# Projection: the roped queries and key of a tile turned by one DMA into one array of 640 columns

## The chip, the cores and the metric

The program runs on the eight cores of one Trainium2 chip. Each core computes one of the eight batch entries, with the same instructions; the cores exchange nothing. The time of an execution is the device time, in microseconds, of the slowest core. The profile is that of one execution, on the slowest of its cores.

## The reference

One layer of an encoder block: a windowed attention branch and a state-space branch from one projection, a gated merge, and a SwiGLU block. x is 4096 rows of 1024 columns a core.

```
h = rmsnorm(x, norm1_g);  proj = h @ w_in
q, k, v, u, g_attn, g_ssm = split(proj)          # 512, 128, 128, 512, 1024, 1024 columns
q, k = partial_rope(q), partial_rope(k)          # first 16 of each head's 64 columns
attn = windowed_gqa(q, k, v, sink)               # 8 query heads, 2 key heads, |i-j| <= 128
ssm  = bidirectional_s5(u, ...)
x = x + (sigmoid(g_attn) * (attn @ w_attn_branch) + sigmoid(g_ssm) * (ssm @ w_ssm_branch)) @ w_out
y = rmsnorm_final(x + SwiGLU(rmsnorm(x)))
```

For the scores, queries and keys must lie with the 64 columns of a head on the partitions, while the projection leaves them with the 128 rows of a tile on the partitions: each tile of 128 x 512 queries and 128 x 128 keys is turned.

## The kernel before

The five engine programs are written out one after another, each with its own order, and meet at semaphores. The stages are the projection, the attention (with the making of the scan's tables), the scan (with the gates), the merge and the feed-forward block.

The projection goes over 32 tiles of 128 rows; eight tiles are a block. SyncE loads x (load_x, four buffers of 512 KB). ScalarE takes the sum of squares (norm_act), VectorE scales to bf16 (norm_dve, line 328), TensorE transposes the tile in eight pieces (tr, norm_pe, line 335), VectorE copies it into hT (evac, line 340). TensorE then makes q, k and v of the tile (qkv, lines 408 and 410) into one of two pairs of PSUM banks. VectorE ropes (rope, lines 1056 to 1061) and ScalarE copies the rest of q and k beside it (line 803) and v (line 805): roped q and k of tile i stand in qkm[i % 2], 640 columns of bf16. TensorE turns them in five transposes into PSUM bank 5 (qk_tr, lines 421 and 422), VectorE copies the four of q to QT (qt, line 1072) and ScalarE the one of k to KT (kt, line 809). From tile 9 on each tile also has one or two u tiles of the block before it (u_tile, line 436, eight matmuls each; u_tiles gives the list by tile; the tiles 8, 16 and 24 have none or only the transposes 10 and 11 of the block before, line 449), copied out by ScalarE (lines 816, 820) and VectorE (lines 1079, 1083).

VectorE's order within tile i is: evac(i + 1), rope(i), qt(i - 1), norm_dve(i + 3), its u tiles, and at some tiles a piece of the table coefficients (pre0 to pre8). ScalarE's is: norm_act(i + 3), at tiles 9, 12 and 14 a piece of the tables with two table loads each, rope(i), kt(i - 1), its u tiles. TensorE's is: tr(i + 1), qkv(i), qk_tr(i - 1), the u tiles. qkv(i) waits for the rope of tile i - 2, and tr(i + 1) for the hT copy of tile i.

SyncE's queue has load_x(t) in turn, each waiting until the norm of tile t - 4 has read its buffer. Behind load 9 stand the loads of B1, B2 and CT2 (512, 512 and 256 KB), behind load 28 that of CT1, which waits for the table piece pre7 of tile 22. hT of a block is stored to memory by one transfer of 2 MB (spill_h, line 1656), behind the loads 12, 20 and 28 and at the end. Behind the last spill the keys of the second head are copied from KT to a second array, KZ[1] (line 1680 of the program, 512 KB within SBUF); GpSimd then clears the half of KT that held them (line 1522), and the first scores (line 476) wait for that. GpSimd loads the weights of the projection at the start and two pieces of 2 MB of the gate weights once all tiles of x are transposed.

SyncE also issues the only transposing DMAs of the kernel, in the feed-forward stage:

```
SP.dma_start_transpose(out=h2T[n % 2][:, :, sub * 128:(sub + 1) * 128], in_=xn0).then_inc(h2_in, 16)
```

That is line 1774, 128 x 1024 bf16 each.

Of the kernel before, what the change touches and what calls it, by code (L numbers as in the profile page):

```python
# [37 lines left out]
def build():  # L38
# [32 lines left out]
    with st:  # L71
# [4 lines left out]
        def sem(name):  # L76
            return st.enter_context(nc.semaphore(name))
# [63 lines left out]
        hTb = [view(R1, [8, 1024]), view(R1 + 16384, [8, 1024])]  # L141
        QT = view(R2, [NT, 512])
        KT = view(R2 + 32768, [L])
        Vx = view(R2 + 40960, [NT, 2, 66])
# [28 lines left out]
        attnT = view(R1, [4, L])  # L173
        KZ = [KT, view(R1, [L])]
        Pt = [[view(R4 + (b * 3 + d) * 1024, [512]) for d in range(3)] for b in range(2)]
# [87 lines left out]
        qkv_done, rope_prod, rope_dve, rope_act = sem("qkv_done"), sem("rope_prod"), sem("rope_dve"), sem("rope_act")  # L263
        qktr_done, QT_done, KT_done = sem("qktr_done"), sem("QT_done"), sem("KT_done")
        u_done, ucm_act, ucm_dve = sem("u_done"), sem("ucm_act"), sem("ucm_dve")
# [121 lines left out]
        def pe_proj():  # L387
# [24 lines left out]

            def qk_tr(i):
                pp, pQ = i % 2, bankb(5)
                PE.wait_ge(rope_dve, i + 1)
                PE.wait_ge(rope_act, i + 1)
                if i >= 1:
                    PE.wait_ge(QT_done, i)
                    PE.wait_ge(KT_done, i)
                for j in range(4):  # L420
                    PE.transpose(pQ[:, j * 128:(j + 1) * 128], qkm[pp][:, j * 128:(j + 1) * 128], ident_b)
                PE.transpose(pQ[:, 512:640], qkm[pp][:, 512:640], ident_b).then_inc(qktr_done, 1)

            def u_tile(blk, j):
                hb = hTb[blk % 2]
                if j < 8:
                    m, pu = blk * 4 + j // 2, bank(6 + j % 2)
                    if j < 2:
                        if blk >= 1:
                            PE.wait_ge(X_dve if j else X_act, 2 * blk)  # L430
                    else:
                        PE.wait_ge(ucm_dve if j % 2 else ucm_act, m)
                    if blk == 0 and j == 0:
                        PE.wait_ge(wu_in, 128)
                    for k in range(8):
                        ins = PE.matmul(pu, lhsT=hb[:, k, j:1024:8], rhs=wA[:, k, 768:1280], start=k == 0, stop=k == 7)  # L436
                    ins.then_inc(u_done, 1)
                else:
                    g4, pX = j - 8, bankb(X_bank(blk, j))
                    PE.wait_ge(ucm_act, 4 * (blk + 1))  # L440
                    PE.wait_ge(ucm_dve, 4 * (blk + 1))
                    if g4 >= 2 and blk < 3:
                        PE.wait_ge(X_dve if j % 2 else X_act, 2 * blk + 1)
                    if g4 == 2 and blk == 3:
                        PE.wait_ge(QT_done, NT)
                        PE.wait_ge(KT_done, NT)
                    for gi in range(8):
                        g = g4 * 8 + gi
                        ins = PE.transpose(pX[:, gi * 128:(gi + 1) * 128], Ucm[:, g].rearrange("p s h -> p (s h)"), ident_b)
                    ins.then_inc(utr_done, 1)  # L450
# [3 lines left out]
            for i in range(NT):  # L454
                if 1 <= i < NT - 1:
                    tr(i + 1)
                qkv(i)
                if i >= 1:
                    qk_tr(i - 1)
                for blk, j in u_tiles(i):  # L460
                    u_tile(blk, j)
            qk_tr(NT - 1)
            u_tile(2, 10)
# [4 lines left out]
        def pe_attn():  # L468
            def scores(it):
                n, kvh = its[it]  # L470
                for d in taps(n):
                    q = score_no[it, d]
                    pS = bank(q % 3)
                    if q >= 3:
                        PE.wait_ge(P_done, q - 2)
                    ins = PE.matmul(pS, lhsT=KZ[kvh][:, (n + d) * 128:(n + d + 1) * 128], rhs=QT[:, n, :],  # L476
                                    start=True, stop=d == 0)
                    if d != 0:
                        ins = PE.matmul(pS, lhsT=ident_b, rhs=maskb[:, 0 if d < 0 else 1, :], start=False, stop=True)  # L479
                    ins.then_inc(score_done, 1)  # L480
# [63 lines left out]

            PE.wait_ge(QT_done, NT)
            PE.wait_ge(KT_done, NT)
            PE.wait_ge(cb2_in, 16)
# [251 lines left out]
        def act_proj():  # L799
# [6 lines left out]

            def kt(i):
                A.wait_ge(QT_done, i + 1)
                A.copy(out=KT[:, i * 128:(i + 1) * 128], in_=bankb(5)[:, 512:640]).then_inc(KT_done, 1)

            def u_tile(blk, j):
# [36 lines left out]
            for i in range(NT):  # L848
# [8 lines left out]
                rope(i)  # L857
                if i >= 1:
                    kt(i - 1)
                for blk, j in u_tiles(i):  # L860
                    if j % 2 == 0:
                        u_tile(blk, j)
            kt(NT - 1)
            A.preload_act_table_set("exp_and_others")
# [5 lines left out]
        def act_attn():  # L870
# [20 lines left out]

            A.wait_ge(QT_done, NT)
            A.wait_ge(u_done, 32)
# [153 lines left out]
        def dve_proj():  # L1047
            def rope(i):
# [4 lines left out]
                if i >= 2:  # L1053
                    DV.wait_ge(qktr_done, i - 1)

# [7 lines left out]
            def evac(i):  # L1063
# [4 lines left out]
                norm_evac(i, tr_bank(i), hTb[blk % 2][:, :, s8 * 128:(s8 + 1) * 128], gT[0])  # L1068

            def qt(i):  # L1070
                DV.wait_ge(qktr_done, i + 1)
                DV.tensor_copy(out=QT[:, i, :], in_=bankb(5)[:, 0:512]).then_inc(QT_done, 1)

# [124 lines left out]
            for i in range(NT):  # L1198
# [4 lines left out]
                rope(i)  # L1203
                if i >= 1:
                    qt(i - 1)
                if i + 3 < NT:
# [20 lines left out]
                if i == 24:  # L1227
                    pre8()
            qt(NT - 1)
            u_tile(2, 11)  # L1230
# [28 lines left out]
        def dve_attn():  # L1259
# [58 lines left out]
            DV.wait_ge(utr_done, 16)  # L1318
            DV.wait_ge(qktr_done, NT)
            DV.wait_ge(hT_out[0], 32)  # L1320
# [181 lines left out]
        def pool_program():  # L1502
# [15 lines left out]
            PL.wait_ge(hT_out[0], 32)  # L1518
            PL.memset(KZ[1][0:64, :], 0.0).then_inc(kz_set, 1)
            PL.wait_ge(k1_in, 16)  # L1520
            PL.wait_ge(kz_set, 1)
            PL.memset(KZ[0][64:128, :], 0.0).then_inc(k0_set, 1)
            PL.wait_ge(k0_set, 1)
# [114 lines left out]
        def sp_program():  # L1638
# [15 lines left out]
            def spill_h(blk):  # L1654
                SP.wait_ge(hT_done, 8 * (blk + 1))
                SP.dma_start(out=hT_d[blk], in_=hTb[blk % 2]).then_inc(hT_out[blk % 2], 16)

            for t in range(NT):
                if t == 2:
                    SP.wait_ge(wA_in[0], 64)  # L1660
# [13 lines left out]
                if t >= 12 and t % 8 == 4:  # L1674
                    spill_h((t - 12) // 8)
            spill_h(3)
            SP.wait_ge(KT_done, NT)
            SP.wait_ge(u_done, 24)
            SP.wait_ge(hT_out[0], 32)
            SP.dma_start(out=KZ[1][64:128, :], in_=KT[64:128, :]).then_inc(k1_in, 16)  # L1680

# [204 lines left out]
```

## Time and profile before

| | |
|---|---|
| median of 3 runs | 1876.46 us |
| lowest and highest of them | 1875.04 and 2205.79 us |
| the profiled execution | 1877.79 us |
| its span on the slowest core (core 7) | 1876.7 us |
| spans of all cores | 1864.7 to 1876.7 us |
| busy of the span: TensorE, VectorE, ScalarE, GpSimd | 1790.7, 843.6, 674.8, 450.4 us |

A span runs from the first to the last instruction of the core. Busy times are sums of instruction durations of an engine; overlapping pieces of pipelined matmuls are counted once. PE stands for TensorE, DVE for VectorE, ACT for ScalarE, POOL for GpSimd, SPq for SyncE's sequencer, which issues transfers; the time of an issue there is not that of its transfer. "To landing" is the time from the issue to the last byte's semaphore.

### The profile page before, as it was taken

To read this page: it belongs to the slowest core of one execution; us is meant where nothing else is said; L and a number is where in the kernel's file an instruction comes from. 1 tells how busy PE (TensorE), PEld (TensorE's weight loads), DVE (VectorE), ACT (ScalarE), POOL (GpSimd) and SP (SyncE) were. 2 spreads that over 40 slices of the span, in tenths; PEclk is the share of its full clock that TensorE was granted. 3 is DMA by queue.
4 is the path that set the end of the run, shared out by engine and by line. 5 is a ranking of instruction groups with operands and counts; after the bars stand their busy time and mean duration, and the time that the engine had idled before them with its cause. 6 is when DMAs were issued, how large, how long until landed. Compare 5 with 4: busy or idle time off the path is not lost.

```text
span 1876.7 us, 30747 instructions; the slowest of 8 cores (1864.7 to 1876.7 us)
## 1 busy us (share of the span) xinstructions
PE 1790.7 (95%) x10120; PEld 901.6 (48%) x10120; DVE 843.6 (45%) x1415; ACT 674.8 (36%) x1252; POOL 450.4 (24%) x465
## 2 busy tenths in 40 slices
PE   6999888799999989999999999999999999999998
PEld 3666455445555544444444444444444444444443
DVE  5786588636666616565732222222322222222222
ACT  4754589767787760001012121211212112121111
POOL 2001688636455514242420000000000000000000
PEclk9999899999999999999999999999999999999999
DMA  9635333685445469999798131212303022130101
GB/s 239 189 115 127 65 117 98 166 186 169 146 148 168 134 147 279 255 245 275 217 190 160 65 92 37 93 34 79 79 34 101 23 98 60 46 104 25 75 1 56
DMA packets 128796, 231.62 MB, mean 123 GB/s; under 512 B 51976, under 2 KB 87364, under 8 KB 121924
## 3 DMA queue, kind: packets, MB, share of 16 engines
q1 hardware_dynamic: 90724, 160.94, 27.7%
q0 software_dynamic: 24768, 28.88, 10.9%
q10 hardware_dynamic: 13152, 39.85, 5.7%
q8 instruction: 87, 1.43, 0.3%
q14 instruction: 65, 0.53, 0.1%
HBM read 174.59 MB, written 76.01 MB: 134 GB/s over the span
## 4 chain that ended last, share of the span: by engine, by line
PE 85%; DMA 4%; issue 3%; DVE 2%; ACT 2%; SPq 2%; POOL 2%; DVEq 0%; ACTq 0%; POOLq 0%
PE psum L787 16%; PE psum L770 16%; PE psum L775 16%; PE psum L596 9%; PE psum L707 6%; PE psum L721 6%; PE psum L436 3%; PE psum L408 2%; PE psum L693 2%; PE psum L476 2%; PE psum L613 1%; PE psum L410 1%; DMA tabs<-arena 1%; SPq L354 1%; DMA arena<-kps 1%
## 5 line engine op out<-in xcount | busy, mean ns | idle before, releaser
L770 PE MATMUL psum<-arena 128*128 128x512 bf16 x1408 | 332.6, 379 | 1.9 <-DVE arena L1436 1.3
L775 PE MATMUL psum<-arena 128*128 128x512 bf16 x1408 | 332.6, 379 | 0.0
L1477 DVE TENSOR_TENSOR arena<-psum,arena 128x512 bf16<-128x512 f32 x176 | 121.7, 691 | 430.1 <-PE psum L775 417.6
L787 PE MATMUL psum<-arena 128*128 128x512 bf16 x1408 | 305.2, 379 | 0.0
L1029 ACT ACTIVATE arena<-psum 128x512 f32<-128x512 f32 x176 | 104.7, 596 | 434.0 <-PE psum L770 434.0
L596 PE MATMUL psum<-arena 128*128 128x512 bf16 x1024 | 232.7, 380 | 9.9 <-ACT arena L937 9.7
L770 PEld LDWEIGHTS psum<-arena 128*128 128x128 bf16 x1408 | 137.6, 98 | 168.7 <-issue 3.2
L787 PEld LDWEIGHTS psum<-arena 128*128 128x128 bf16 x1408 | 137.8, 98 | 166.1
L775 PEld LDWEIGHTS psum<-arena 128*128 128x128 bf16 x1408 | 137.8, 98 | 166.1
L1592 POOL TENSOR_SCALAR arena<-arena 128x1 f32<-128x1 f32 x64 | 12.2, 190 | 851.7 <-ACT arena L1037 516.7
L596 PEld LDWEIGHTS psum<-arena 128*128 128x128 bf16 x1024 | 99.3, 98 | 119.7 <-issue 13.6
L1037 ACT ACTIVATE arena<-arena 128x1024 bf16<-128x1024 f32 x32 | 33.8, 1057 | 291.7 <-DVE arena L1487 291.7
L1487 DVE TENSOR_TENSOR arena<-psum,arena 128x512 f32<-128x512 f32 x64 | 44.3, 692 | 169.2 <-PE psum L787 169.2
L1610 POOL TENSOR_TENSOR arena<-arena 128x512 bf16<-128x512 f32 x64 | 82.6, 1292 | 151.5 <-DVE arena L1421 151.3
L707 PE MATMUL psum<-arena 128*128 128x512 bf16 x512 | 112.5, 379 | 1.8 <-DVE arena L1411 1.8
L721 PE MATMUL psum<-arena 128*128 128x512 bf16 x512 | 112.0, 379 | 1.7 <-POOL arena L1610 1.7
L878 ACT ACTIVATE arena<-psum 128x512 bf16<-128x512 f32 x188 | 100.1, 637 | 19.0 <-PE psum L479 19.0
L1261 DVE TENSOR_TENSOR arena<-arena 128x512 bf16<-128x512 f32 (+1 forms) x80 | 88.9, 1111 | 17.9 <-DMA tabs<-arena 8.8
L1421 DVE TENSOR_TENSOR arena<-psum,arena 128x512 f32<-128x512 f32 x128 | 87.4, 690 | 21.1 <-PE psum L707 20.1
L408 PE MATMUL psum<-arena 128*128 128x512 bf16 x256 | 87.6, 387 | 7.9 <-DMA arena<-w_in 7.4
L937 ACT ACTIVATE arena<-psum 128x512 f32<-128x512 f32 x128 | 75.9, 594 | 41.4 <-PE psum L596 34.0
L1538 POOL TENSOR_TENSOR arena<-arena 128x512 f32<-128x512 f32 x64 | 87.2, 1370 | 1.8 <-DVE arena L1261 1.8
(150 smaller groups left out, 2209.0 us busy)
## 6 DMA issues: line engine op xcount, KB each, us to landing
arena<-x SPq DMA_DIRECT2D x64, 512.0 KB, 7.4
arena<-x2s SPq DMA_DIRECT2D x64, 512.0 KB, 4.4
tabs<-arena SPq DMA_DIRECT2D x16, 1024.0 KB, 4.1
arena<-tabs SPq DMA_DIRECT2D x32, 512.0 KB
sgs<-arena ACTq DMA_DIRECT2D x16, 1024.0 KB, 6.2
arena<-sgs SPq DMA_DIRECT2D x16, 1024.0 KB, 11.2
x2s<-arena ACTq DMA_DIRECT2D x32, 512.0 KB, 8.7
y<-arena SPq DMA_DIRECT2D x32, 512.0 KB, 2.6
```

The costliest lines, as they stand in the source:

```text
L408: PE.matmul(pq, lhsT=lhs, rhs=wA[:, k, 0:512].rearrange("p (a j d) -> p j a d", a=2, j=4), start=k == 0, stop=k == 7)
L596: ins = PE.matmul(gate_bank(q), lhsT=wgc[m // 4][:, k, (m % 4) * 128:(m % 4 + 1) * 128], rhs=hTg[n % 2][:, k, :], start=k == 0, stop=k == 7)
L707: ins = PE.matmul(bank((6, 7, 0, 1)[q % 4]), lhsT=wbr[:, ki, mo * 128:(mo + 1) * 128], rhs=src[:, ki, cs], start=ki == 0, stop=ki == 3)
L721: ins = PE.matmul(bank(4 + half), lhsT=mgT[:, k, sub * 128:(sub + 1) * 128], rhs=wout[:, k, half * 512:(half + 1) * 512], start=k == 0, st ...
L770: ins = PE.matmul(bank(mo % 2), lhsT=wfg[mo // 4][:, k, ms], rhs=hh[:, k, :], start=k == 0, stop=k == 7)
L775: ins = PE.matmul(bank(2 + mo % 2), lhsT=wfu[mo // 4][:, k, ms], rhs=hh[:, k, :], start=k == 0, stop=k == 7)
L787: ins = PE.matmul(bank(4 + half), lhsT=aT[:, mo, sub * 128:(sub + 1) * 128], rhs=wfd[mo // 4][:, mo % 4, half * 512:(half + 1) * 512], sta ...
L878: A.activation(out=Pt[it % 2][d + 1], in_=bank(q % 3), func=AF.Exp, scale=0.125).then_inc(P_done, 1)
L1029: A.activation(out=sgf[mo % 2], in_=bank(mo % 2), func=AF.Silu).then_inc(sgf_done, 1)
L1261: return DV.tensor_tensor(out=out, in0=in0, in1=in1, op=op)
L1421: DV.tensor_tensor(out=t12[q % 4], in0=bank((6, 7, 0, 1)[q % 4]), in1=sgi[n % 2][br][:, mo, :], op=ALU.mult).then_inc(t12_done, 1)
L1477: DV.tensor_tensor(out=aT[:, mo, :], in0=bank(2 + mo % 2), in1=sgf[mo % 2], op=ALU.mult).then_inc(aT_done, 1)
```

## The change

One transposing DMA per tile, issued by SyncE (turn_qk), takes the five blocks of 128 columns of qkm to one array QK of 32 tiles of 640 columns. qk_tr, qt and kt go, and with them their semaphores; qkm[i % 2] is written again when the turn of tile i - 2 has landed (qk_in). turn_qk(t - 7) stands ahead of load_x(t) on SyncE's queue; the last seven stand behind the loads, with the last spill behind turn 29. The scores read QK; the copy of the second head's keys reads 128 of each 640 columns, and the clearing writes the same columns. The waits of TensorE, ScalarE, VectorE and SyncE for the old semaphores are replaced by waits for qk_in and the rope semaphores.

```diff
...
-        QT = view(R2, [NT, 512])
-        KT = view(R2 + 32768, [L])
+        QK = view(R2, [NT, 640])
...
-        KZ = [KT, view(R1, [L])]
+        KZ1 = view(R1, [NT, 128])
+
+        def key_tile(kvh, t):
+            return KZ1[:, t, :] if kvh else QK[:, t, 512:640]
+
...
-        qktr_done, QT_done, KT_done = sem("qktr_done"), sem("QT_done"), sem("KT_done")
+        qk_in = [sem("qk_in%d" % k) for k in range(2)]
...
-            def qk_tr(i):
-                pp, pQ = i % 2, bankb(5)
-                PE.wait_ge(rope_dve, i + 1)
-                PE.wait_ge(rope_act, i + 1)
-                if i >= 1:
-                    PE.wait_ge(QT_done, i)
-                    PE.wait_ge(KT_done, i)
-                for j in range(4):
-                    PE.transpose(pQ[:, j * 128:(j + 1) * 128], qkm[pp][:, j * 128:(j + 1) * 128], ident_b)
-                PE.transpose(pQ[:, 512:640], qkm[pp][:, 512:640], ident_b).then_inc(qktr_done, 1)
...
-                    if g4 == 2 and blk == 3:
-                        PE.wait_ge(QT_done, NT)
-                        PE.wait_ge(KT_done, NT)
+                    if g4 == 3 and blk == 3:
+                        PE.wait_ge(rope_dve, NT)
+                        PE.wait_ge(rope_act, NT)
...
-                if i >= 1:
-                    qk_tr(i - 1)
-            qk_tr(NT - 1)
...
-                    ins = PE.matmul(pS, lhsT=KZ[kvh][:, (n + d) * 128:(n + d + 1) * 128], rhs=QT[:, n, :],
+                    ins = PE.matmul(pS, lhsT=key_tile(kvh, n + d), rhs=QK[:, n, 0:512],
...
-            PE.wait_ge(QT_done, NT)
-            PE.wait_ge(KT_done, NT)
+            for k in range(2):
+                PE.wait_ge(qk_in[k], 16 * 16)
+            PE.wait_ge(rope_dve, NT)
+            PE.wait_ge(rope_act, NT)
...
-            def kt(i):
-                A.wait_ge(QT_done, i + 1)
-                A.copy(out=KT[:, i * 128:(i + 1) * 128], in_=bankb(5)[:, 512:640]).then_inc(KT_done, 1)
-
...
-                if i >= 1:
-                    kt(i - 1)
-            kt(NT - 1)
...
-            A.wait_ge(QT_done, NT)
...
                 if i >= 2:
-                    DV.wait_ge(qktr_done, i - 1)
+                    DV.wait_ge(qk_in[i % 2], 16 * (i // 2))
...
-            def qt(i):
-                DV.wait_ge(qktr_done, i + 1)
-                DV.tensor_copy(out=QT[:, i, :], in_=bankb(5)[:, 0:512]).then_inc(QT_done, 1)
...
-                if i >= 1:
-                    qt(i - 1)
...
-            qt(NT - 1)
...
-            DV.wait_ge(qktr_done, NT)
+            for k in range(2):
+                DV.wait_ge(qk_in[k], 16 * 16)
...
-            PL.memset(KZ[1][0:64, :], 0.0).then_inc(kz_set, 1)
+            PL.memset(KZ1[0:64], 0.0).then_inc(kz_set, 1)
             PL.wait_ge(k1_in, 16)
             PL.wait_ge(kz_set, 1)
-            PL.memset(KZ[0][64:128, :], 0.0).then_inc(k0_set, 1)
+            PL.memset(QK[64:128, :, 512:640], 0.0).then_inc(k0_set, 1)
...
+            def turn_qk(i):
+                SP.wait_ge(rope_dve, i + 1)
+                SP.wait_ge(rope_act, i + 1)
+                if i >= 2:
+                    SP.wait_ge(qk_in[i % 2], 16 * (i // 2))
+                SP.dma_start_transpose(out=QK[:, i, :].rearrange("p (j c) -> p j c", j=5), in_=qkm[i % 2]).then_inc(qk_in[i % 2], 16)
+
             for t in range(NT):
+                if t >= 7:
+                    turn_qk(t - 7)
                 if t == 2:
                     SP.wait_ge(wA_in[0], 64)
                 load_x(t)
...
-            spill_h(3)
-            SP.wait_ge(KT_done, NT)
+            for i in range(NT - 7, NT):
+                turn_qk(i)
+                if i == NT - 3:
+                    spill_h(3)
+            for k in range(2):
+                SP.wait_ge(qk_in[k], 16 * 16)
             SP.wait_ge(u_done, 24)
             SP.wait_ge(hT_out[0], 32)
-            SP.dma_start(out=KZ[1][64:128, :], in_=KT[64:128, :]).then_inc(k1_in, 16)
+            SP.dma_start(out=KZ1[64:128], in_=QK[64:128, :, 512:640]).then_inc(k1_in, 16)
```

## Rows read from the trace of the kernel before

**Rows 1.** Stretches: us, then busy of PE, PEld, DVE, ACT, POOL, PEclk, DMA, GB/s

```profile
24.00:60.00 36.00, 35.11 (x270) 23.00 (x270) 30.92 (x79) 23.91 (x60) 3.51 (x6) 0.95 1.02 286
150.00:174.00 24.00, 24.00 (x175) 16.17 (x175) 17.03 (x40) 10.96 (x28) 0.82 (x1) 1.00 0.11 31
182.00:206.00 24.00, 20.66 (x120) 12.57 (x119) 8.04 (x18) 7.42 (x11) 3.86 (x2) 0.86 0.72 120
```

**Rows 2.** Timeline of TensorE in tile 17: start, us, engine, line, operation

```profile
101.35 0.39 PE L421 MATMUL psum<-arena 128*128 128x128 bf16 x4
...
101.63 1.68 PE L436 MATMUL psum<-arena 128*128 128x512 bf16 x7
```

**Rows 3.** Timeline of VectorE: rope of tiles 3, 5, 8, 24; one qt

```profile
35.73 0.32 DVE L1056 TENSOR_TENSOR arena<-psum,arena 128x160 f32<-128x160 f32 x1
...
36.69 0.42 DVE L1072 COPY arena<-psum 128x512 bf16<-128x512 bf16 x1
...
42.48 0.32 DVE L1056 TENSOR_TENSOR arena<-psum,arena 128x160 f32<-128x160 f32 x1
...
53.01 0.33 DVE L1056 TENSOR_TENSOR arena<-psum,arena 128x160 f32<-128x160 f32 x1
...
142.92 0.31 DVE L1056 TENSOR_TENSOR arena<-psum,arena 128x160 f32<-128x160 f32 x1
```

**Rows 4.** Timeline of ScalarE: the last copy of rope in tile 3

```profile
36.82 0.27 ACT L805 CAST arena<-psum 128x128 bf16<-128x128 f32 x1
```

**Rows 5.** Waits of TensorE, 20 to 206 us: us in total, times, longest

```profile
PE psum L421 <- ACT arena L809: 2.7, 2, 1.8
```

**Rows 6.** Transposing DMAs of line 1774; DMA packets around one of them

```profile
L1774 SPq DMA_TRANSPOSE arena<-arena x28: 1222/1223/1517, 976.7 to 1698.9; - x28
...
DMA to landing us min/median/max: 3.0/3.1/19.0
...
q1 hardware_dynamic: 1056, 0.26, 33.4%
```

**Rows 7.** x loads issued from 30 to 35 us, and their landing

```profile
L1643 SPq DMA_DIRECT2D arena<-x x2: 328/328/328, 31.4 to 34.8; - x2
...
DMA to landing us min/median/max: 7.6/7.6/7.7
```

**Rows 8.** SyncE: three spills, their landing, the x load behind the first

```profile
46.00 0.33 SPq L1656 DMA_DIRECT2D hTs<-arena  x1
48.25 0.33 SPq L1643 DMA_DIRECT2D arena<-x  x1
...
138.29 0.33 SPq L1656 DMA_DIRECT2D hTs<-arena  x1
...
174.02 0.33 SPq L1656 DMA_DIRECT2D hTs<-arena  x1
...
DMA to landing us min/median/max: 10.7/12.1/14.1
...
DMA to landing us min/median/max: 12.0/12.0/12.0
```

**Rows 9.** Timeline of ScalarE: copy of a turned u tile in tile 24

```profile
144.55 1.02 ACT L820 COPY arena<-psum 128x1024 bf16<-128x1024 bf16 x1
```

**Rows 10.** Chain that ended last, in order of time: two pairs of u tiles

```profile
56.75 3.46 PE psum L436 x16
...
146.74 3.46 PE psum L436 x16
```

**Rows 11.** End: last u tiles, KZ[1] copy to landing, second memset, first scores

```profile
185.78 16.82 PE L436 MATMUL psum<-arena 128*128 128x512 bf16 x64 [1.92 <-ACT arena L820]
...
DMA to landing us min/median/max: 8.5/8.5/8.5
...
192.10 3.51 POOL L1522 MEMSET arena<- 64x4096 bf16 x1 [11.18 <-DMA arena<-arena]
...
205.41 0.59 PE L476 MATMUL psum<-arena 128*128 128x512 bf16 x2
```

## The prediction

> **What bounds the kernel now.** I read the busy time by stretches first, then the timelines of the engines around one tile, then the waits, then SyncE's issues and the times to landing. The change lies in the projection (to 205.41 us [rows 11]); what follows starts when the first score matmul does, so a microsecond won or lost there is won or lost in the span, and I cost nothing behind it.
>
> The projection has three parts. Up to tile 8 there are no u tiles: VectorE gives a tile every (42.48 - 35.73) / 2 = 3.38 us [rows 3], TensorE is busy 35.1 of 36 us, and the DMA engines are full at a share of 1.02 and 286 GB/s [rows 1]. From tile 9 on TensorE has the u tiles too and sets the pace (24.00 of 24.00 us late in the stage) while the DMA share falls to 0.11 [rows 1]. Four times a 2 MB spill of hT is put on SyncE's queue; it takes 10.7 to 14.1 us to land [rows 8]. At the end stands a chain: copy of the keys into KZ1, GpSimd's memset, first scores [rows 11].
>
> **What is removed.** In the PE program a tile's five transposes begin at 101.35 and the u matmuls behind them at 101.63 [rows 2]: 0.28 us a tile. In the 23 tiles from 9 to 31, where TensorE sets the pace, that is 6.4 us. VectorE's copy to QT takes 0.42 us [rows 3]; in the eight tiles that VectorE paces, 3.4 us at most, and I take that. TensorE's waits for ScalarE's copy to KT, 2.7 us in two places [rows 5], go with them; the longer one is in tile 15, close behind the second spill, so I take 1.5. Together 11.3 us of gain. ScalarE's own saving is hidden: its next copies wait for VectorE or TensorE in nearly every tile.
>
> **What is added: the price of one turn.** The only transposing DMAs of this trace are the 28 of the last stage, 1024 columns each: 1.22 us on SyncE, 3.0 us from issue to landing at best, 3.1 in the median, 19.0 at worst [rows 6]. Alone, one kept the 16 engines busy for 33.4% of 4 us, 1.34 us, in 1056 packets for 0.26 MB, some 250 bytes each [rows 6]. For 640 columns I estimate five eighths: 0.84 us of the engines and some 0.8 us on SyncE. Landing lies between 3.0 and 19.0 us; near the low end where the engines are idle, and behind whatever stands ahead of it where they are not. That SyncE's transfers land in their order the rows show: the x load issued at 48.25, 2.25 us behind the first spill, landed at 60.3 [rows 8], against 7.7 us at most for two loads with no spill ahead [rows 7].
>
> The Trainium skill ("VectorE: DVE Perf Modes", The three transpose paths) speaks against the change: 1309 ns by DMA for a 128x128 block, 390 ns on TensorE, and it advises TensorE where the result may go to PSUM. Five blocks one after the other would be 6.5 us by it, which the row of 3.1 us for eight blocks contradicts. By that page the front tiles would take (6.5 + 1.4) / 2 = 4.0 us, and the sum below would be about 1.3 us higher.
>
> **Where the turn becomes a wait.** Queries have two buffers (qkm), so rope of tile i now waits on VectorE for the turn of tile i - 2. Behind it in VectorE's order stand the next norm, the next hT copy and the u copies; TensorE waits for those. From the end of ScalarE's copies (37.09 [rows 4]) to rope two tiles later (42.48 [rows 3]) there are 5.4 us. Five places:
>
> Front, tiles 0 to 8. One x load of 512 KB is under way whenever a turn is issued; turn 3 stands behind the load issued at 34.8, which lands at 42.5 [rows 7], and behind the loads of B1, B2 and CT2, 1.31 MB, 4.6 us at 286 GB/s [rows 1]. It is due at 42.48, so it is 0 to 4.6 us late; what is late once delays all that follows. Far bounds: nothing, or 19.0 us each [rows 6]. I take 3.5, nearer to the rows of this queue.
>
> First spill. It is issued at 46.00 and turn 6 just behind it, so turn 6 lands at about 60.3 like the x load [rows 8]; rope of tile 8 stood at 53.01 [rows 3], 7.3 us earlier. TensorE has work until 56.75 + 3.46 = 60.2 [rows 10], then needs the hT copy that comes one VectorE round (3.38 less 0.42, 3.0 us) after that rope starts: 63.3. Stall 3.1 us (0 to 7.3).
>
> Third spill. SyncE waits ahead of it for the load of CT1, so turn 22 is issued only behind the spill of 138.29 and lands at 149.0 or, by the x load's lag, 149.9 [rows 8]. Rope of tile 24 stood at 142.92 [rows 3]. ScalarE's copies end 1.36 us after a rope starts (35.73 to 37.09 [rows 3, 4]), then it copies a turned u tile in 1.0 us [rows 9], which the next u matmuls need: 152.3, where they began at 146.74 [rows 10]. Stall 5.5 us (0 to 7.0). The second spill I count only in the 1.5 above.
>
> Clock. After the 1.92 us wait before 185.78, 64 matmuls took 16.82 us instead of 4 x 3.46 = 13.8 [rows 10, 11], with the granted clock at 0.86 over that stretch [rows 1], so part of it ran at the lower of the two levels, 1.2 GHz. Two longer stalls may each cost such 3.0 us, or nothing; I take 3.0 together (0 to 6).
>
> End. Turns 30 and 31 are behind the last spill, which lands at 174.02 + 14.1 = 188.1 [rows 8]. Two turns at 0.84, the copy at 8.5 and the memset at 3.51 [rows 11] end at 201.8, ahead of 205.41 by 3.6 us, cover that the gains behind the last spill shorten. KZ1's copy now reads pieces of 256 bytes, 2048 of them, by the packets of rows 6 some 2.6 us of the engines, which 8.5 holds. If the GpSimd weight loads that run then push both turns to 19.0 us [rows 6], the end is 219.1, 13.7 late. I take 2.0 (0 to 13.7). The waits of VectorE and ScalarE moved to the new semaphores lie before the same point, so hidden.
>
> **Sum.** 3.5 + 3.1 + 5.5 + 3.0 + 2.0 = 17.1 of loss against 11.3 of gain: +5.8 us. The profiled execution took 1877.8 us (span 1876.7), 1.3 above the median of 1876.5. So 1883.6 on its scale, 1882 on the median's.
>
> **Rivals.** (1) Every turn lands in time, also beside a spill, because small packets get through: all waits are nothing and 11.3 us are won, 1865 us. The 3.1 us median speaks for it, the x load landing at 60.3 against it. 0.15. (2) The other side, slower by over 2%: turns crawl wherever the engines are full. At 19.0 us a pair of front tiles takes 19.0 + 1.36 us, a tile 10.2 instead of 3.38; eight tiles lose 54 instead of 3.5: about 1933. It decides from a landing of 14.1 us on, where the front loses 35 and the time reaches 1914. The 19.0 row speaks for it; but that transpose ran beside weight loads of another queue, which in the front end early. 0.05. (3) The end chain decides: 13.7 instead of 2.0 gives 1894. The copy and both turns share the engines with 2 MB of weights, but their sum with measured times still leaves 3.6 us. 0.15.
>
> **Numbers.** The forecast keeps 0.65 and by its own bounds holds 1870 to 1896. The range 1867 to 1904 adds the end chain and part of a slower front (up to 25 us) and leaves out rival 1 at its full gain and rival 2. A difference under about 2% (37.5 us) is what a measurement of this kernel can barely tell from none: within it lie the forecast and rivals 1 and 3, 0.94; slower 0.05; faster 0.01, since the gain cannot exceed 11.3 us by these rows.
>
> **What would show it.** Right: TensorE's u matmuls follow the last q/k/v matmul directly; VectorE waits for DMA at tiles 8 and 24, with TensorE idle some 3 and 5 us after; late tiles are 0.28 us shorter; turns land in 3 us after 65 us and in over 10 us behind a spill. Wrong: turns that land out of order, ahead of a spill (then 1865); every front rope waiting (then towards rival 2); GpSimd's second memset ending after the last u transposes (rival 3).

## The result, and the profile after

The kernel after takes 1888.17 us (median of four runs, 1886.74 to 1892.0), the kernel before in the same comparison 1875.75: a ratio of 1.0067, 95% interval [1.005, 1.0085], so some 12 us slower (9 to 16). Predicted were 1882, 5.8 more than before, in a range of 1867 to 1904. The ratios, here and below, leave out executions in a slower state, which shows as a lower granted clock on the cores of a die; of those of before, one (2205.79 us) was such. The profiled execution took 1886.7 us, its span on the slowest core (core 0) 1885.7. "After" and "before" below mean these two kernels; in the code of after rope is L1039, the turn L1640, the spill L1633, the q/k/v matmuls L411 and L413, the u matmuls L428, their transposes L441, the scores L465 and GpSimd's second clearing L1499.

The stretches answer to [rows 1]. First the busy time by stretch (columns as there):

```profile
24.00:60.00 36.00, 28.89 (x187) 17.02 (x186) 22.54 (x56) 15.15 (x38) 3.40 (x6) 0.86 1.06 259
...
150.00:174.00 24.00, 17.85 (x106) 10.84 (x107) 13.33 (x26) 8.02 (x18) 0.00 (x0) 0.86 0.71 134
...
182.00:206.00 24.00, 20.92 (x125) 12.47 (x124) 9.15 (x20) 6.87 (x13) 5.29 (x3) 0.86 0.84 155
...
40.00:44.00 4.00, 4.00 (x21) 2.16 (x20) 2.04 (x4) 1.66 (x5) 0.00 (x0) 0.66 1.15 205
...
52.00:56.00 4.00, 2.55 (x14) 1.61 (x15) 3.79 (x9) 2.77 (x8) 0.00 (x0) 0.62 0.68 130
```

TensorE was busy 6.2 us less in the front stretch (28.89 where 35.11 stood) and 6.2 less in the late one (17.85, where 24.00 stood): the first eight tiles and the third spill. In both the granted clock fell from 0.95 and 1.00 to 0.86. The last two lines show where it fell in the front: twice, near 42 and near 54 us. The stretch from 182 us is much as it was.

The second view is the timeline of VectorE, the rope of tiles 2, 4, 5, 7, 8, 16, 24 and 31; the bracket is the idle time ahead of it and what ended it. Of these, tiles 5, 8 and 24 answer to [rows 3].

```profile
35.93 0.33 DVE L1039 TENSOR_TENSOR arena<-psum,arena 128x160 f32<-128x160 f32 x1 [3.26 <-DMA arena<-arena]
...
44.06 0.33 DVE L1039 TENSOR_TENSOR arena<-psum,arena 128x160 f32<-128x160 f32 x1 [1.91 <-PE psum L413]
...
50.07 0.33 DVE L1039 TENSOR_TENSOR arena<-psum,arena 128x160 f32<-128x160 f32 x1 [2.89 <-DMA arena<-arena]
...
58.26 0.32 DVE L1039 TENSOR_TENSOR arena<-psum,arena 128x160 f32<-128x160 f32 x1 [2.04 <-PE psum L413]
...
66.97 0.33 DVE L1039 TENSOR_TENSOR arena<-psum,arena 128x160 f32<-128x160 f32 x1 [5.59 <-DMA arena<-arena]
...
107.05 0.32 DVE L1039 TENSOR_TENSOR arena<-psum,arena 128x160 f32<-128x160 f32 x1 [0.30 <-DMA arena<-arena]
...
156.93 0.33 DVE L1039 TENSOR_TENSOR arena<-psum,arena 128x160 f32<-128x160 f32 x1 [7.13 <-DMA arena<-arena]
...
192.76 0.32 DVE L1039 TENSOR_TENSOR arena<-psum,arena 128x160 f32<-128x160 f32 x1 [1.98 <-PE psum L413]
```

Rope waits for a turn at five tiles of this core: 2, 5, 8, 16 and 24. On all eight cores it waits at 2 (2.5 to 5.1 us), 5 (1.7 to 4.3), 8 (3.6 to 6.3) and 24 (5.1 to 7.1). At tiles 4 and 7 it then waits about 2 us for TensorE, whose own work had come late and ran at the lower clock. Tile 8 begins 14.0 us later than before (53.01), tile 24 again 14.0 (142.92): in the tiles between the two spills half of it is won back (tile 23 is 7.1 behind, 145.55 against 138.43), and then lost again.

Third, the chain that ended last, from 20 to 225 us, in order of time (start, us, what). It runs through six transfers within SBUF, 61.4 us together:

```profile
26.21 9.62 DMA arena<-arena
...
45.56 6.30 DMA arena<-arena
...
54.59 12.28 DMA arena<-arena
...
145.58 11.26 DMA arena<-arena
159.36 5.03 PE psum L428 x16
...
194.25 16.73 DMA arena<-arena
211.16 5.18 DMA arena<-arena
216.51 3.52 POOL arena L1499
```

Five of the six are turns: the very first, one more in the front, those issued 1.1 and 0.6 us behind the first and the third spill, and the last turn of all, which shares the engines with the last spill and with GpSimd's weight loads. The sixth, at 211.16, is the copy to KZ1. The spills land in 10.7 to 14.6 us, as before [rows 8]. The u pair at 159.36 takes 5.03 us where it took 3.46 [rows 10].

Fourth, the turns themselves, by line: number and issue times (ns, least, median, most), then issue to landing; and TensorE behind the first spill, in tile 16, behind the third spill and around the end.

```profile
L1640 SPq DMA_TRANSPOSE arena<-arena x32: 1199/1202/5379, 26.2 to 194.2; - x32
...
DMA to landing us min/median/max: 2.6/3.8/16.7
```

```profile
70.35 0.61 PE L338 MATMUL psum<-arena 128*128 128x128 bf16 x8 [2.05 <-DVE arena L343]
...
109.93 0.27 PE L413 MATMUL psum<-arena 128*128 128x256 bf16 x1
110.04 2.32 PE L428 MATMUL psum<-arena 128*128 128x512 bf16 x10
...
159.36 5.03 PE L428 MATMUL psum<-arena 128*128 128x512 bf16 x16 [6.10 <-ACT arena L807]
...
197.61 16.73 PE L428 MATMUL psum<-arena 128*128 128x512 bf16 x64 [1.37 <-ACT arena L807]
...
215.28 1.95 PE L441 MATMUL psum<-arena 128*128 128x128 bf16 x32 [0.94 <-DVE arena L1058]
220.16 0.96 PE L465 MATMUL psum<-arena 128*128 128x512 bf16 x2 [2.93 <-POOL arena L1499]
```

The first line and the fourth show what the first and the third spill cost TensorE: 2.05 and 6.10 us without work. The second and third answer to [rows 2]: the u matmuls follow the last q/k/v matmul at its own pace, so the transposes' time is indeed gone. The last three answer to [rows 11]: first scores at 220.16 instead of 205.41. As a median over the eight cores the first score moved from 205.0 to 218.7 us, 13.7, of which the time shows 12.4.

### The profile page after: what moved, and what is told of

Same layout as the page of the kernel before. It is cut to its first block, busy times and chain, and to the rows that moved or that the text cites. A ratio compares the mean times of both kernels' runs of the same rounds, so it can differ in the third digit from the quotient of the medians.

```text
span 1885.7 us, 30302 instructions; the slowest of 8 cores (1877.2 to 1885.7 us)
## 1 busy us (share of the span) xinstructions
PE 1788.3 (95%) x9960; PEld 894.5 (47%) x9960; DVE 833.9 (44%) x1383; ACT 667.1 (35%) x1220; POOL 450.2 (24%) x465
## 3 DMA queue, kind: packets, MB, share of 16 engines
q0 software_dynamic: 24768, 28.88, 10.7%
## 4 chain that ended last, share of the span: by engine, by line
PE 82%; DMA 7%; issue 3%; DVE 3%; ACT 2%; POOL 2%; SPq 1%; DVEq 0%; ACTq 0%; POOLq 0%
PE psum L778 16%; PE psum L761 16%; PE psum L766 16%; PE psum L587 10%; PE psum L712 6%; PE psum L698 6%; DMA arena<-arena 3%; PE psum L465 2%; PE psum L684 2%; PE psum L428 1%; PE psum L604 1%; PE psum L411 1%; DMA arena<-kps 1%; PE psum L468 1%; PE psum L486 1%
## 5 line engine op out<-in xcount | busy, mean ns | idle before, releaser
L1569 POOL TENSOR_SCALAR arena<-arena 128x1 f32<-128x1 f32 x64 | 12.3, 192 | 851.3 <-ACT arena L1020 515.8
L411 PE MATMUL psum<-arena 128*128 128x512 bf16 x256 | 90.3, 396 | 8.9 <-DMA arena<-w_in 7.1
```

The source lines that it names most:

```text
L411: PE.matmul(pq, lhsT=lhs, rhs=wA[:, k, 0:512].rearrange("p (a j d) -> p j a d", a=2, j=4), start=k == 0, stop=k == 7)
```

## The experiments

Theory: the loss is the wait of rope for a turn, which comes from three things together, two buffers, a turn behind a spill on one queue, and full DMA engines in the front. Rivals: the turns cost engine or SyncE time whether waited for or not; the loss is made at the end chain; the removed work was worth less than 11 us. The table sums up the runs: start of rope in tiles 7, 10 and 31 and the wait for a turn at tiles 8 and 24 (all on the slowest core of the run), the median over eight cores of the first score, and the ratio to before.

| run | tile 7 | wait 8 | tile 10 | wait 24 | tile 31 | first score | ratio, 95% |
|---|---|---|---|---|---|---|---|
| before | 49.56 | | 63.43 | | 180.01 | 205.0 | 1 |
| after | 58.26 | 5.59 | 73.73 | 7.13 | 192.76 | 218.7 | 1.0067 [1.005, 1.0085] |
| e10_no_turns_clean | 48.27 | | 61.74 | | 172.41 | 197.7 | 0.9951 [0.9929, 0.9974] |
| e2_four_buffers | 50.72 | 0 | 64.15 | 0 | 175.78 | 202.5 | 1.0001 [0.9986, 1.0016] |
| e3_act_spills | 58.57 | 5.44 | 73.89 | 1.60 | 186.53 | 215.5 | 1.0048 [1.003, 1.0065] |
| e4_last_spill | 55.91 | 6.60 | 72.39 | 6.52 | 192.43 | 218.3 | 1.0059 [1.004, 1.0077] |
| e5_late_b | 54.06 | 6.90 | 73.74 | 6.93 | 192.37 | 218.6 | 1.0071 [1.0053, 1.0089] |
| e8_quarter_spills | 60.11 | 0 | 73.37 | 2.61 | 186.79 | 213.1 | 1.0022 [1.001, 1.0034] |
| e11_quarter_last | 59.32 | 0 | 72.58 | 2.05 | 185.41 | 208.0 | 1.0005 [0.9986, 1.0024] |
| e6_four_last | 50.57 | 0 | 64.68 | 0 | 176.11 | 200.6 | 0.9971 [0.9957, 0.9985] |
| e9_four_quarter_last_b | 50.03 | 0 | 63.29 | 0 | 174.14 | 199.9 | 0.9967 [0.9956, 0.9978] |

The cores of one run differ: in after, tile 7 begins between 55.1 and 60.1 us and tile 10 between 69.8 and 74.1. A difference of a few us in these columns can be one between cores, so medians over the eight cores stand beside the readings that need them.

**What the removal is worth, first try.** All turns are taken out; QK is cleared once by GpSimd.

```diff
+            PL.memset(QK[:, 0:16], 0.0).then_inc(qk_in[0], 1)
+            PL.memset(QK[:, 16:32], 0.0).then_inc(qk_in[0], 1)
...
-                if i >= 2:
-                    DV.wait_ge(qk_in[i % 2], 16 * (i // 2))
...
-                if t >= 7:
-                    turn_qk(t - 7)
```

> Leaves out all 32 turns and every wait for them; GpSimd clears QK instead, so the scores are computed from zeros. Theory (the removed transposes and copies are worth 8 to 11 us, and all of the measured loss is the turns'): 1865 to 1868 us against 1875.8 before and 1888.2 with the change. Rival (the removal is worth little, because another engine paces the tiles): 1872 to 1876.

The ratio was 1.0066 [1.0038, 1.0094], as slow as after, and for a reason that has nothing to do with the turns. In the timelines of VectorE and of GpSimd the clearing lies beside one norm of a tile (L331), which took 0.75 us in after:

```profile
25.94 19.32 DVE L331 TENSOR_SCALAR arena<-arena 128x1024 bf16<-128x1024 f32 x1
```

```profile
27.41 8.73 POOL L1483 MEMSET arena<- 128x10240 bf16 x1
35.98 8.73 POOL L1484 MEMSET arena<- 128x10240 bf16 x1
```

So the time of this run tells nothing of the turns. From tile 2 to tile 31 rope moved 140.07 us on, before 147.65, a gain of 7.6 in the part that the clearing didn't touch.

**What the removal is worth, clean.** No turns and no clearing; scores and key copy read arrays that are in SBUF anyway.

```diff
+        Vf = view(R4, [4096])
+        Xf = view(R3, [NT, 512])
...
-                    ins = PE.matmul(pS, lhsT=key_tile(kvh, n + d), rhs=QK[:, n, 0:512],
+                    ins = PE.matmul(pS, lhsT=key_tile(kvh, n + d), rhs=Xf[:, n, :],
...
-            SP.dma_start(out=KZ1[64:128], in_=QK[64:128, :, 512:640]).then_inc(k1_in, 16)
+            SP.dma_start(out=KZ1[64:128], in_=Vf[64:128, 0:4096]).then_inc(k1_in, 16)
```

> No turns and no waits for them, without the clearing by GpSimd that stopped VectorE in the earlier run; the scores read the array X in place of queries and keys, and the copy to KZ1 reads weights, so the attention is computed from other data of the same size. Theory (removal alone is worth 7.6 us to tile 31, as the tiles behind the clearing showed, and some 1 us at the end): rope of tile 31 at 172 to 173 us, last u transposes at 196 to 197, 1866 to 1871 us. Rival (the full 11.3 us that were worked out): tile 31 at 169 to 170, 1862 to 1865.

0.9951 [0.9929, 0.9974], 9.2 us faster than before (5 to 13). Rope of tiles 7, 8, 10 and 31 in VectorE's timeline:

```profile
48.27 0.33 DVE L1038 TENSOR_TENSOR arena<-psum,arena 128x160 f32<-128x160 f32 x1 [0.52 <-PE psum L415]
...
51.59 0.32 DVE L1038 TENSOR_TENSOR arena<-psum,arena 128x160 f32<-128x160 f32 x1
...
61.74 0.33 DVE L1038 TENSOR_TENSOR arena<-psum,arena 128x160 f32<-128x160 f32 x1 [1.23 <-PE psum L415]
...
172.41 0.33 DVE L1038 TENSOR_TENSOR arena<-psum,arena 128x160 f32<-128x160 f32 x1 [1.91 <-PE psum L415]
```

TensorE's pace is what rope waits for now, never a transfer. The median start of the last u transpose falls from 204.9 us to 195.0. Its first scores wait for VectorE's copies of the turned u tiles (2.5 us on seven of eight cores), as they read them here, so its time may understate the gain. This run is the ceiling, and against it the losses of after can be laid out, below.

**Two buffers or four.** The places of tiles 30 and 31 in QK are free until late; up to tile 27 they serve as a third and a fourth qkm.

```diff
+        qk_slot = [i % 4 if i < NT - 4 else i % 2 for i in range(NT)]
+        qk_buf = [qkm[0], qkm[1], QK[:, NT - 2, :], QK[:, NT - 1, :]]
...
-                dq = qkm[pp].rearrange("p (h d) -> p h d", h=10)
+                dq = qk_buf[qk_slot[i]].rearrange("p (h d) -> p h d", h=10)
```

> Four buffers of roped queries and key instead of two (the last two tiles of QK lend their place until tile 27), so that rope of a tile waits for the turn four tiles back. Theory (the loss is this wait; landings of 9 to 12 us fit into four tiles): VectorE's waits for a turn, 19.2 us in five places, fall below 2 us, first scores come some 10 us earlier, 1874 to 1879 us, the rest held by the turns behind the last spill. Rival (the turns' own transfers fill engines that are full anyway, and x comes late): waits for x take their place, 1884 to 1889.

1.0001 [0.9986, 1.0016]: the whole loss against before is gone. The turns behind the first spill land no sooner. The rows are rope of tiles 8 and 10 in VectorE's timeline, then the landing of the turn issued at 49.2 us, just behind the first spill:

```profile
54.44 0.33 DVE L1044 TENSOR_TENSOR arena<-psum,arena 128x160 f32<-128x160 f32 x1 [0.47 <-PE psum L418]
...
64.15 0.33 DVE L1044 TENSOR_TENSOR arena<-psum,arena 128x160 f32<-128x160 f32 x1 [1.33 <-DMA arena<-arena]
...
DMA to landing us min/median/max: 14.9/14.9/14.9
```

14.9 us here, 12.3 in after; yet VectorE waits 1.33 us in all instead of 19.2. The wait for the buffer was the loss, not the transfer.

**Order on the queue or full engines.** All four spills go from SyncE's to ScalarE's queue, behind the rope of tiles 6, 14, 22 and 30.

```diff
+                if i % 8 == 6:
+                    A.wait_ge(hT_done, i + 2)
+                    A.dma_start(out=hT_d[i // 8], in_=hTb[i // 8 % 2]).then_inc(hT_out[i // 8 % 2], 16)
```

> The four 2 MB spills of hT are issued by ScalarE behind its rope copies, at nearly the same time, so on another queue than the turns. Theory (a turn lands late because it stands in order behind the spill on SyncE's queue): turns 6, 22, 30 and 31 land in under 7 us beside a spill, VectorE's waits at tiles 8 and 24 (5.6 and 7.1 us) fall below 2, 1877 to 1882 us. Rival (the engines are simply full during a spill, whatever the queue): the same turns land in over 9 us, 1886 to 1890.

1.0048 [1.003, 1.0065]. The two spills answer differently. Rope of tiles 8 and 24, then the landings of turns 6 and 22:

```profile
67.13 0.33 DVE L1042 TENSOR_TENSOR arena<-psum,arena 128x160 f32<-128x160 f32 x1 [5.44 <-DMA arena<-arena]
...
151.23 0.32 DVE L1042 TENSOR_TENSOR arena<-psum,arena 128x160 f32<-128x160 f32 x1 [1.60 <-DMA arena<-arena]
...
DMA to landing us min/median/max: 12.4/12.4/12.4
...
DMA to landing us min/median/max: 6.2/6.2/6.2
```

At the first spill, issued 0.75 us ahead of turn 6 on the other queue, the turn still takes 12.4 us: order alone doesn't explain it. At the third, turn 22 lands in 6.2 instead of 11.3 us and the wait falls from 7.13 to 1.60. But there the edit moved more than the queue. On SyncE's queue the third spill stands behind the load of CT1, which waits for a table piece, and goes out at 145.00; ScalarE issues it at 140.23 while the turn goes out at nearly the same time as before (144.94 for 145.58), so the spill has 4.7 us of lead instead of 0.6. Whether the order or the lead shortened that landing this run doesn't show. At the last spill the lead is small again (182.94, turn 30 at 183.7), and turns 30 and 31 take 19.2 us each on a queue without a spill; the first scores then wait 3.4 to 7.9 us for GpSimd's clearing, which takes back part of the gain. The expected landing under 7 us came for one turn of four. The Trainium skill ("DMA: Bandwidth & Descriptors", Queues, rings and completion order) says that SyncE and ScalarE have each their own rings, but on the same 16 engines, which go from ring to ring packet by packet. The 12.4 and 19.2 us agree with engines that both queues share.

**Waits in the front: cause or place.** The loads of B1, B2 and CT2 go from behind load 9 to behind load 16.

```diff
-                if t == 9:
+                if t == 16:
```

> The changed kernel with the loads of B1, B2 and CT2 (1.31 MB) behind x load 16 instead of 9. Theory (in the front a turn is late by what stands ahead of it): turn 3 lands 3 us earlier, VectorE's wait for a turn at tile 5 (1.6 to 3.7 us so far) falls under 0.5, first scores 2 to 4 us earlier, 1884 to 1886 us. Rival (the x loads alone keep the front's engines full): the wait only moves to another tile, 1887 to 1889.

1.0071 [1.0053, 1.0089], as after. The wait at tile 5 is gone, and tile 7 begins 4.2 us earlier (54.06); but tile 8 waits 6.90 instead of 5.59 and tile 10 begins at 73.74, after 73.73. The rows are rope of tiles 5, 8 and 10:

```profile
47.31 0.32 DVE L1039 TENSOR_TENSOR arena<-psum,arena 128x160 f32<-128x160 f32 x1
...
64.08 0.33 DVE L1039 TENSOR_TENSOR arena<-psum,arena 128x160 f32<-128x160 f32 x1 [6.90 <-DMA arena<-arena]
...
73.74 0.33 DVE L1039 TENSOR_TENSOR arena<-psum,arena 128x160 f32<-128x160 f32 x1 [2.92 <-PE psum L413]
```

Medians over the cores say the same: tile 7 at 54.3 instead of 57.4, tile 10 at 72.8 both times. The rival was right: what is saved ahead of the first spill is met again at it.

**Smaller spills.** Three of the spills go in four transfers of 512 KB, one behind each of four x loads (12 to 15, 20 to 23, 28 to 31); the last goes in four at once.

```diff
+            def spill_h(blk, quarter=0):
+                for q in (range(4) if blk == 3 else [quarter]):
+                    SP.wait_ge(hT_done, 8 * (blk + 1))
+                    SP.dma_start(out=hT_d[blk][:, 2 * q:2 * q + 2, :], in_=hTb[blk % 2][:, 2 * q:2 * q + 2, :]).then_inc(hT_out[blk % 2], 16)
...
-                if t >= 12 and t % 8 == 4:
-                    spill_h((t - 12) // 8)
+                if t >= 12 and t % 8 >= 4:
+                    spill_h((t - 12) // 8, t % 4)
```

> The changed kernel, two buffers, the first three spills each cut into four transfers of 512 KB, one behind each of four x loads. Theory (order on the queue): no turn has more than 512 KB of spill ahead, VectorE's waits at tiles 8 and 24 (5.6 and 7.1 us) fall below 2.5 and 1.5, 1876 to 1882 us. Rival for the first spill (the engines are full there whatever the order, as the spill on ScalarE's queue left the wait at 5.4): tile 8 still waits over 4 us, 1881 to 1885.

1.0022 [1.001, 1.0034]. The waits for the spills shrink (none at tile 8, 2.61 at tile 24, where under 1.5 was expected), and the way from tile 23 to 24 takes 6.9 us instead of 11.4. Queue and time of the first transfer are as in after; what stands ahead of turns 6 and 22 is 512 KB of spill instead of 2 MB. So the amount of spill issued just ahead of a turn is what held it. The front is no better than in after: waits of 3.89 and 3.70 at tiles 2 and 5, tile 10 at 73.37. And part of the gain meets the end chain. TensorE's timeline at the first scores:

```profile
215.20 1.01 PE L465 MATMUL psum<-arena 128*128 128x512 bf16 x2 [6.66 <-POOL arena L1499]
```

6.66 us of waiting for GpSimd's clearing, where after has 2.93.

**The last spill behind the last turn**, alone in after, and together with the quarter spills:

```diff
-                if i == NT - 3:
+                if i == NT - 1:
                     spill_h(3)
```

> The last spill stands behind turn 31 instead of turn 29. Theory (the first scores wait 2.9 us for GpSimd's memset because turns 30 and 31 are behind that spill): they land in under 8 us, the wait of TensorE at the first scores is gone, 1884 to 1886 us. Rival (the weight loads of GpSimd that run then hold the turns just as long): landings stay over 12 us and the time at 1887 to 1889.

> Two buffers, spills in quarters, and the last spill behind turn 31. Theory (with the spills in quarters the projection ends 8 us earlier, but first scores wait 6 to 7 us for the chain behind the last spill): that wait falls to 1 to 3 us, first scores at 207 to 211 us, 1876 to 1880 us. Rival (the chain is held by the weight loads of GpSimd, not by the spill): the wait stays over 5, 1882 to 1884.

Alone: 1.0059 [1.004, 1.0077]. The median over the cores of the first score moves from 218.7 to 218.3 only. Turns 30 and 31 land in 11.3 and 11.5 us instead of 16.0 and 16.7, neither under 8 as expected nor over 12 as by the rival. TensorE's wait ahead of the first score falls (mean over the cores from 3.0 to 1.5 us), but the work ahead of it comes later: the last u transpose begins 0.6 us later in the median. Why, these runs don't show; rope of tile 31 alone spreads from 187.6 to 193.5 over the cores of after. With the quarter spills: 1.0005 [0.9986, 1.0024], against 1.0022 without; the first score comes 5.1 us sooner (213.1 to 208.0). So the end chain is worth something only where the rest is quick enough to run into it.

**A version that beats both.** Four buffers and the last spill last; and these two with the quarter spills and the late loads.

> Four buffers and the last spill behind turn 31. Theory (with four buffers only the end chain is left: first scores wait 2.5 to 5 us for it): that wait falls under 2 us, first scores at 199 to 201 us, 1872 to 1875 us against 1876 to 1878 before. Rival (what is won before the scores is given back at the start of the scan, where tables and weights come by DMA): first scores earlier, total within 1 us of the run with four buffers alone.

> Four buffers, spills in quarters, the last behind turn 31, B1, B2 and CT2 behind load 16. Theory: nothing in the projection waits for a turn and x is not late in the front, so first scores come at 196 to 199 us, 7.6 us gained as without turns, 1867 to 1872 us. Rival (the turns' load on full engines stays in the front): u tiles of block 3 end later than 198, 1873 to 1877.

0.9971 [0.9957, 0.9985] and 0.9967 [0.9956, 0.9978]: faster than before by some 5 to 6 us, with intervals that exclude no change. They are 3 to 4 us from the ceiling, by intervals that overlap with its own. The further two edits add nothing that these runs can tell; with them the first scores come at 199.9, not at 196 to 199 as expected.

## Why the prediction was right or wrong

Each loss is after against e10_no_turns_clean, at the rope that follows the place, and each gain is before against it: first on one core of each, the slowest, then as medians over the eight cores.

| term | predicted | measured | medians |
|---|---|---|---|
| gain, tiles 0 to 8 (VectorE's copy to QT) | 3.4 | 53.01 - 51.59 = 1.4 | 1.1 |
| gain, tiles 9 to 31 (transposes; wait for KT in tile 15) | 6.4 + 1.5 | (180.01 - 53.01) - (172.41 - 51.59) = 6.2 | 6.2 |
| front | 3.5 | at tile 7: 58.26 - 48.27 = 10.0 | 9.1 |
| first spill | 3.1 | at tile 10: 73.73 - 61.74 = 12.0, less 10.0 = 2.0 | 1.8 |
| tiles 10 to 23 | 0 | at tile 23: 145.55 - 132.96 = 12.6, less 12.0 = 0.6 | 0.8 |
| third spill | 5.5 | at tile 31: 192.76 - 172.41 = 20.4, less 12.6 = 7.8 | 7.4 |
| clock | 3.0 | inside the front and the third spill | |
| end | 2.0 | 2.9 on core 0 | 2.9 |

**The front is the step that failed.** "I take 3.5" was a lateness of 0 to 4.6 us of one turn (turn 3), charged once. On core 0 two turns are late, 0 and 3, by 3.26 and 2.89 us (on six cores turn 1 as well, by 0.3 to 1.1); turn 0 wasn't counted, though it is issued at 26.21 into full engines, like turn 3, and lands in 9.62 us. And each of the two waits costs again: TensorE, left without work, runs at a granted clock of 0.66 and 0.62 in the 4 us around 42 and 54, and rope waits another 1.91 and 2.04 us for it. The four waits come to 10.1 us, the measured 10.0. The lower clock had a term of its own, but for "two longer stalls", the spills; here it fell behind waits of 3 us. The cores differ in it: on cores 1, 5 and 7, which wait 1.7 to 2.0 us at tile 5, the granted clock stays at 1.00 from 52 to 58 us, and tile 7 begins at 55.1 to 56.1; on cores 0, 2, 4 and 6, which wait 2.7 to 4.3 us there, it is 0.50 to 0.74, and tile 7 begins at 58.3 to 60.1. Core 3 lies between (2.3 us, 0.79, 56.5).

**Front and first spill are not two terms.** Together I had 6.6, measured are 12.0 (medians 10.9). The late loads lower the front to 6.1 in the median, and the first spill then costs 4.9 instead of 1.8: 11.0 together. In the six runs with two buffers and turns the median of tile 10 lies between 72.0 and 73.6 us, wherever the waits lie, and in the three with four buffers between 63.3 and 64.7. The quarter spills take away the price of the first spill, but tile 7 began later in that run (58.7 in the median), though the edit adds nothing ahead of it, and tile 10 came only 0.8 us sooner. That the full engines set this common time is likely from the share of 1.06, but no run with less x data tested it.

**First spill.** Its mechanism, turn 6 behind the spill on the queue, is half right. Turn 6 landed in 12.3 us, rope waited 5.59 where I had 7.3 as lateness, and TensorE 2.05 where I had 3.1; but without the spill on its queue the turn landed in 12.4. A smaller transfer ahead of it took the wait away on six of eight cores, and left at most 1.3 us.

**Third spill.** Rope 24 waits 7.13 us (7.0 was the bound at that place), TensorE then stands idle 6.10 (predicted 5.5) and runs its next pair in 5.03 instead of 3.46 us: 1.6 of clock. 6.10 + 1.57 = 7.7 of the 7.8. Place and size held, and so did the path by rope and ScalarE's copies to TensorE. That order on the queue is what holds the turn, as argued from the x load that landed behind the spill, no run shows by itself: the spill on the other queue also went out 4.8 us sooner, and where it didn't, at the first spill and the last, the turns took as long as in after or longer. Less spill just ahead of the turn shortened the wait (2.61 us). Behind the second spill rope waited 0.30 us, and up to 1.5 on other cores.

**The gain.** To rope 31, 11.3 were expected and 7.6 measured. In the late tiles 6.4 + 1.5 became 6.2; the 1.5 was for TensorE's longer wait for the copy to KT, in tile 15, and around that tile rope gains no such step. In the front I took VectorE's 0.42 us a tile as full gain, for VectorE paced these tiles. Without the copy it paces them no longer: in e10_no_turns_clean rope waits 0.2 to 0.5 us for TensorE in every second tile, and 3.4 became 1.4. To the last u transpose, the median over the cores shows 9.9. The further 2.3, behind the last rope, lie mainly in the last 64 u matmuls and were no term of mine: they took 16.82 us on the core of [rows 11], at a granted clock of 0.82 from 184 to 203 us (six other cores 0.82 to 0.91, one 1.00). In e10_no_turns_clean they took 14.0 us on five cores, with the clock at 1.00 from 176 to 192 us. What kept the clock up there is open: TensorE stood idle for 1.37 us right ahead of them, for 1.92 us in [rows 11], but for 2.17 on the one core of before whose clock stayed up.

**The end.** Turns 30 and 31 took 16.0 and 16.7 us, near the far bound of 19.0; still the wait is 2.9 us on core 0 and 1.8 to 4.6 on six others; on the eighth the first score waits for VectorE instead. The rest of the chain's delay is covered, because TensorE came late as well. This is the third rival's mechanism at a small size, and at 5.5 to 7.4 us with the quarter spills.

**Sum.** To rope 31 the losses are 20.4 and the gain 7.6, so 12.75, and the first scores and the time follow. The forecast was 5.8. Of the difference of 7.0 the front has 6.5, the smaller gain 3.7, the third spill 2.3 and tiles 10 to 23 0.6; against these stand 1.1 of the first spill and the 3.0 and 2.0 that I had set apart for the clock and the end. That 1888 lies in the range is owed to the room that it left for a slower front, not to the sum. Of the first rival nothing is left, turns did wait. The second had the right place, the front, and a far larger price than landings of 2.6 to 9.6 us give there.

**The price of a turn.** 0.8 us on SyncE was estimated; it is 1.20, against 1.22 for 1024 columns [rows 6]. Quiet ones land in 2.6 us. From the 1309 ns that the Trainium skill ("VectorE: DVE Perf Modes", The three transpose paths) states for one 128x128 block by DMA, the prediction estimated 6.5 us for five blocks one after the other. The quiet landing of 2.6 us contradicts that estimate; the measurement decides. The 1.3 us that the prediction draws from it for the front come out at 1.1 by its own terms, 8 x (3.95 - 3.38) less 3.5.

## What to carry to other kernels

Where a transfer takes the place of a copy, cost first the buffer that now waits for its landing: the same late turns cost 12 us with two buffers and nothing against before with four. A wait of 3 us on an engine that feeds TensorE cost 5 here, as TensorE ran at a lower clock behind it; on the cores where the wait was 2 us and the clock stayed up, the second wait was 0.61 us. And waits that follow each other under full DMA engines aren't summed: taking one away, with the late loads, moved it to the next.

## What the runs showed of the hardware

- Beside two clearings by GpSimd, 128 x 10240 of bf16 and 8.73 us each, one norm of VectorE took 19.32 us instead of 0.75.
- Cores with the same program differ in the granted clock: over the last 64 u matmuls it was 0.82 to 0.91 on seven cores of before and 1.00 on one, in e10_no_turns_clean 1.00 on five and 0.79 to 0.89 on three.
- The landing of one and the same 128 x 640 turn went from 2.6 us (quiet) over 4.3 to 9.6 (the first five, in the front) and 11.3 to 12.3 (behind a 2 MB spill) to 16.0 and 16.7 us (behind a 2 MB spill and beside weight loads). With the spill on the other queue, issued 0.75 us ahead, it was 12.4 us, and 19.2 beside spill and weight loads.
- SyncE's issue of a turn took 1.20 us for 640 columns and 1.22 for 1024, and up to 5.38 us beside the last spill; the x load issued right behind a turn took 0.53 instead of 0.33 us on the queue [rows 8].
